# Norm factors between stages: computed on columns by token, then spread by a product with diagonals

**Trace summary.** One profiled execution on the slowest core, in us unless ns is written; L12 is line 12 of the kernel. 1 busy time (PEld: TensorE's weight loads), 2 busy tenths in 40 slices (PEclk: granted clock), 3 DMA queues, 4 the chain that ended last, 5 costly groups with the idle time before them and its releaser, 6 DMA issues.

```text
span 2099.1 us, 30779 instructions
## 1 busy us (share of the span) xinstructions
PE 2017.9 (96%) x13002; PEld 1436.1 (68%) x13002; DVE 1155.1 (55%) x1936; ACT 764.5 (36%) x1191; POOL 203.4 (10%) x187
## 2 busy tenths in 40 slices
PE   6999999999998999999999989998999999999998
PEld 3856644444443896444444438987999999999998
DVE  3844533333222765333332328988699675778983
ACT  4333211111111542111111118867555454445552
POOL 0000000000000000000000000034145100003530
PEclk9999999999999999999999999999999999999999
DMA  9889899999999868999999995463555554435552
GB/s 357 301 292 352 355 423 423 423 423 423 424 423 419 312 248 339 423 424 423 422 424 424 422 397 204 162 202 121 161 167 175 201 173 121 128 111 172 170 182 92
DMA packets 211421, 621.08 MB, mean 296 GB/s; under 512 B 16272, under 2 KB 99536, under 8 KB 161872
## 3 DMA queue, kind: packets, MB, share of 16 engines
q1 hardware_dynamic: 207152, 613.58, 75.8%
q10 hardware_dynamic: 4128, 5.49, 0.8%
HBM read 617.95 MB, written 1.08 MB: 295 GB/s over the span
## 4 chain that ended last, share of the span: by engine, by line
PE 74%; DMA 18%; DVE 4%; ACT 2%; issue 1%; SPq 1%; POOL 0%; DVEq 0%; ACTq 0%
PE bank L830 34%; PE bank L1665 14%; DMA ring<-in_moe_w_up 11%; PE bank L1674 7%; PE bank L818 3%; DMA residual<-in_moe_w_up 2%; PE bank L1644 2%; PE bank L1681 2%; DMA normed<-in_moe_w_down 1%; DMA normed<-in_moe_w_up 1%; PE bank L602 1%; PE bank L888 1%; PE bank L1175 1%; PE bank L889 1%; DMA ring<-in_w_mod 1%; PE bank L894 1%
## 5 line engine op out<-in xcount | busy, mean ns | idle before, releaser
L830 PE MATMUL bank<-normed_rounded,ring_rounded 128*128 128x256 f32 x3424 | 415.1, 283 | 0.4 <-ACT normed_rounded L950 0.3
L830 PEld LDWEIGHTS bank<-normed_rounded,ring_rounded 128*128 128x128 f32 x3424 | 410.4, 189 | 2.6 <-ACT normed_rounded L950 1.3
L1665 PE MATMUL bank<-ring,arena 128*64 128x512 f32 x1536 | 349.8, 593 | 19.0 <-DMA ring<-in_moe_w_up 19.0
L338 DVE TENSOR_TENSOR ring_rounded<-ring,ring_rounded 128x2048 fp32r<-128x2048 f32 (+1 forms) x128 | 285.5, 2273 | 69.4 <-ACT ring_rounded L329 69.4
L830 PE MATMUL bank<-arena_rounded,ring_rounded 128*128 128x256 f32 (+1 forms) x2288 | 290.5, 286 | 3.8 <-DVE arena_rounded L1478 2.0
L830 PEld LDWEIGHTS bank<-arena_rounded,ring_rounded 128*128 128x128 f32 x2288 | 279.3, 189 | 7.7 <-DVE arena_rounded L1478 2.4
L1665 PEld LDWEIGHTS bank<-ring,arena 128*64 128x64 f32 x1536 | 114.6, 137 | 239.1 <-issue 237.3
L2086 DVE TENSOR_TENSOR arena<-arena,bank 64x512 f32<-64x512 f32 x64 | 43.5, 679 | 364.9 <-ACT arena L1883 364.9
L329 ACT ACTIVATE ring_rounded<-ring 128x2048 fp32r<-128x2048 f32 (+1 forms) x128 | 226.4, 1820 | 37.5 <-DMA ring<-in_ffn_w_down 32.0
L2079 DVE SCALAR_TENSOR_TENSOR arena_rounded<-bank,arena,arena_rounded 64x512 fp32r<-64x512 f32 x128 | 96.0, 750 | 226.2 <-ACT arena_rounded L1899 224.2
L1883 ACT ACTIVATE arena<-bank 64x512 f32<-64x512 f32 x64 | 38.2, 596 | 386.6 <-PE bank L1665 386.6
(11 more groups left out here) (319 smaller groups left out, 2458.9 us busy)
## 6 DMA issues: line engine op xcount, KB each, us to landing
ring<-in_moe_w_up SPq DMA_DIRECT2D x96, 1024.0 KB, 25.2
ring<-in_moe_w_gate SPq DMA_DIRECT2D x96, 1024.0 KB, 23.9
ring<-in_moe_w_down SPq DMA_DIRECT2D x96, 1024.0 KB, 23.8
ring<-in_ffn_w_up SPq DMA_DIRECT2D x44, 1024.0 KB, 6.7
ring<-in_w_mod SPq DMA_DIRECT2D x20, 2048.0 KB, 12.9
ring<-in_ssm_w_in SPq DMA_DIRECT2D x12, 2048.0 KB, 8.1
ring<-in_ffn_w_down SPq DMA_DIRECT2D x10, 2048.0 KB, 7.9
arena<-in_moe_w_gate SPq DMA_DIRECT2D x16, 1024.0 KB, 24.0
```

The lines of the kernel that those rows point to most:

```text
L338: e.tensor_tensor(ring.rounded[slot][:, cols].bitcast(F32R), ring.slots[slot][:, cols], ring.rounded[(self.number + 1) % RING][:, cols], A ...
L830: end = e.matmul(out, lhs.bitcast(F32R), rhs.bitcast(F32R), start=start and n == 0 and k == 0, stop=stop and n == 2 and k == n_k - 1)
L1665: ends[i] = e.matmul(bank[rows, :], xt[:, n * KD // 2 + j, :], weights[:, j, :], start=n == 0 and j == 0, stop=n == 1 and j == KD // 2 - 1)
```

**Old kernel.**

- median of 3 runs: 2105.34 us
- profiled execution, its own time: 2100.91 us
- its span: 2099.1 us
- PE busy: 2017.9 us (96%)
- DVE busy: 1155.1 us (55%)
- ACT busy: 764.5 us (36%)
- chain that ended last: PE 74%, DMA 18%, DVE 4%, ACT 2%
- HBM read: 617.95 MB

**Task.**

```python
def _rmsnorm(x, g):
    xf = x.astype(jnp.float32)
    y = xf * lax.rsqrt(jnp.mean(xf * xf, axis=-1, keepdims=True) + NORM_EPS)
    return (y * g.astype(jnp.float32)).astype(x.dtype)

def _modulate(x, g, shift, scale):
    return _rmsnorm(x, g) * (1 + scale) + shift
```

**Patch.** All eight norms that stand between stages or at the end take part; the norms inside MLA, the first norm of all and "final 1" keep the old form. The squares become the stationary operand, two columns of 1/1024 the moving one, for each half of the tokens. The root and the reciprocal act on 128x4 values. Two scalings of the identity make diagonals in `rstd`, a product with a matrix of ones spreads them over the partitions, and VectorE reads the factor from PSUM.

```diff
+    def by_token_sum(self, e, squares, first, final):
+        bank, ones = self.k.banks.of("normed", self.name), self.k.mat(f"ones_{D}")[:, 0:2]
+        for t in range(NT):
+            end = e.matmul(bank[:, 2 * t:2 * t + 2], squares[:, t * P:(t + 1) * P], ones, start=first and t == 0,
+                           stop=final and t == NT - 1)
+        return end
 ...
         buf = self.buffers[n % len(self.buffers)]
+        if self.by_token:
+            return self.by_token_sum(e, buf, n == 0, final)
         return e.matmul(self.k.banks.of("root", self.name)[:, 0:self.T], self.k.mat(f"ones_{D}"), buf, start=n == 0, stop=final)
 ...
 class PooledSquares(Squares):
 ...
             w.wait_ge(*k.pool.at("added", self.name, n - 1))
-            e.matmul(bank, k.mat(f"ones_{D}"), self.total, start=True, stop=False)
+            self.by_token_sum(e, self.total, True, False)
             w.wait_ge(*k.act.at("square", self.name, n))
-            e.matmul(bank, k.mat(f"ones_{D}"), self.buffers[n % 2], start=False, stop=True
-                     ).then_inc(*k.pe.up("sums", self.name))
-            k.banks.drop("root", self.name)
+            self.by_token_sum(e, self.buffers[n % 2], False, True).then_inc(*k.pe.up("sums", self.name))
+            k.banks.drop("normed", self.name)
 ...
+    def token_root_scalar(self, e, w, name, eps=NORM_EPS):
+        w.wait_ge(*self.pe.at("sums", name))
+        e.activation(self.narrow[:, :], self.banks.of("normed", name)[:, 0:2 * NT], ACT.Sqrt, bias=eps
+                     ).then_inc(*self.act.up("root", name))
+
+    def token_root_vector(self, e, w, name):
+        w.wait_ge(*self.act.at("root", name))
+        e.reciprocal(self.narrow[:, :], self.narrow[:, :]).then_inc(*self.dve.up())
+        w.wait_ge(*self.dve.now())
+        for t in range(NT):
+            e.tensor_scalar(self.rstd[:, t * P:(t + 1) * P], self.mat("ident"), self.narrow[:, 2 * t:2 * t + 1], None, ALU.mult
+                            ).then_inc(*self.dve.up())
+        self.dve.mark("diagonals", name)
+
+    def spread_tensor(self, e, w, name):
+        w.wait_ge(*self.dve.at("diagonals", name))
+        e.matmul(self.banks.of("normed", name)[:, 0:SEQ], self.mat("ones"), self.rstd[:, 0:SEQ], start=True, stop=True
+                 ).then_inc(*self.pe.up("spread", name))
+
+    def spread_vector(self, w, name):
+        w.wait_ge(*self.pe.at("spread", name))
+        return self.banks.of("normed", name)[:, 0:SEQ]
 ...
 (experts, TensorE, at the start and at the end of the stage)
+        k.keep_warm(e, w, ("in front of", key), 6)
+        k.spread_tensor(e, w, self.norm)
         for at in (10, 11):
             self.last_steps.step_tensor(e, w, at, turn=False)
         k.meet(w, self.before)
 ...
             self.squares.tile_tensor(e, w, m, m == KD - 1)
         k.keep_warm(e, w, key, 16)
         self.more_tensor(e)
 ...
         pe.mark("end", key)
-        k.keep_warm(e, w, ("behind", key), 14)
+        k.keep_warm(e, w, ("behind", key), 6)
+        k.spread_tensor(e, w, key)
+        k.keep_warm(e, w, ("spread", key), 10)
 ...
 (ssm, and in the same way both ffn and dilated)
-        k.keep_warm(e, w, "ssm", 26)
+        k.keep_warm(e, w, "ssm", 8)
+        k.spread_tensor(e, w, "ssm out")
+        k.keep_warm(e, w, "ssm out", 10)
```

More of the change, by code:

```diff
@@ L26 @@
 SEQ = 256
+NT = SEQ // P
 CTX = 256
@@ L648, with __init__ @@
 class Squares:
-    def __init__(self, k, name, T, buffers, scale=None):
-        self.k, self.name, self.T, self.buffers, self.scale = k, name, T, buffers, scale
+    def __init__(self, k, name, T, buffers, scale=None, by_token=True):
+        self.k, self.name, self.T, self.buffers, self.scale, self.by_token = k, name, T, buffers, scale, by_token
     def square(self, e, n, value):
@@ L667, in open_tensor, with bank_key @@
         k = self.k
-        _, emptied = k.banks.next(k.act, "root", self.name)
-        k.banks.hold("root", self.name)
+        _, emptied = k.banks.next(*((k.dve, "normed") if self.by_token else (k.act, "root")), self.name)
+        k.banks.hold(self.bank_key(), self.name)
         w.wait_ge(*emptied)
+    def bank_key(self):
+        return "normed" if self.by_token else "root"
+    def by_token_sum(self, e, squares, first, final):
[4 more added lines that the diff above has]
+        return end
     def sum(self, e, n, final):
         buf = self.buffers[n % len(self.buffers)]
+        if self.by_token:
+            return self.by_token_sum(e, buf, n == 0, final)
         return e.matmul(self.k.banks.of("root", self.name)[:, 0:self.T], self.k.mat(f"ones_{D}"), buf, start=n == 0, stop=final)
@@ L682, in tile_tensor @@
             k.pe.mark("sums", self.name)
-            k.banks.drop("root", self.name)
-    def close_tensor(self):
-        self.k.banks.drop("root", self.name)
+            k.banks.drop(self.bank_key(), self.name)
 class PooledSquares(Squares):
@@ L717, in tile_tensor @@
         if final:
-            bank = k.banks.of("root", self.name)[:, 0:self.T]
             w.wait_ge(*k.pool.at("added", self.name, n - 1))
-            e.matmul(bank, k.mat(f"ones_{D}"), self.total, start=True, stop=False)
+            self.by_token_sum(e, self.total, True, False)
             w.wait_ge(*k.act.at("square", self.name, n))
-            e.matmul(bank, k.mat(f"ones_{D}"), self.buffers[n % 2], start=False, stop=True
-                     ).then_inc(*k.pe.up("sums", self.name))
-            k.banks.drop("root", self.name)
+            self.by_token_sum(e, self.buffers[n % 2], False, True).then_inc(*k.pe.up("sums", self.name))
+            k.banks.drop("normed", self.name)
 class Kernel:
@@ L747, in __init__ @@
         self.silu_cond = self.sb("silu_cond", [P, KD, 32])
+        self.narrow = self.sb("narrow", [P, 2 * NT])
         self.root_of_one, self.n_pooled = self.sb("root_of_one", [P, 8]), 0
         self.twice = self.sb("twice", [P, 2, KD])
-        self.arena_size = 17488
+        self.arena_size = 17472
         self.arena_tensor, self.arena_rounded = self.twins("arena", [P, self.arena_size])
@@ L928, in root_vector, with norm_value_vector, norm_parts_vector @@
         w.wait_ge(*self.dve.now())
-    def norm_value_vector(self, e, w, tag, k, value, gain):
-        e.scalar_tensor_tensor(value(k), self.X[:, k, 0:SEQ], gain[:, k:k + 1], self.rstd[:, 0:SEQ], ALU.mult, ALU.mult
+    def token_root_scalar(self, e, w, name, eps=NORM_EPS):
[17 more added lines that the diff above has]
+        return self.banks.of("normed", name)[:, 0:SEQ]
+    def norm_value_vector(self, e, w, tag, k, value, gain, rstd):
+        e.scalar_tensor_tensor(value(k), self.X[:, k, 0:SEQ], gain[:, k:k + 1], rstd, ALU.mult, ALU.mult
                                ).then_inc(*self.dve.up(tag, "value", k))
-    def norm_parts_vector(self, e, w, tag, value, gain, high, low, chunk=None):
+    def norm_parts_vector(self, e, w, tag, value, gain, high, low, rstd, chunk=None):
         def lower(k):
@@ L940, in norm_parts_vector @@
         for k in range(KD):
-            self.norm_value_vector(e, w, tag, k, value, gain)
+            self.norm_value_vector(e, w, tag, k, value, gain, rstd)
             if chunk and k % 2 and k > 1:
@@ L955, in norm_tiles, with modulated_parts_vector @@
         return lambda part, k: (self.dve.at(tag, "low", k) if part else self.act.at(tag, "high", k))
-    def modulated_parts_vector(self, e, w, tag, layer, T, high, low, chunk=None):
+    def modulated_parts_vector(self, e, w, tag, layer, T, high, low, rstd, chunk=None):
         halves = [(c, slice(c * SEQ, (c + 1) * SEQ)) for c in range(T // SEQ)]
@@ L969, in modulated_parts_vector @@
                 e.scalar_tensor_tensor(self.A[:, k, cols], self.X[:, k, cols], self.gain[:, layer, 0, k, c:c + 1],
-                                       self.rstd[:, cols], ALU.mult, ALU.mult).then_inc(*self.dve.up(tag, "value", k, c))
+                                       rstd[:, cols], ALU.mult, ALU.mult).then_inc(*self.dve.up(tag, "value", k, c))
             if chunk and k % 2 and k > 1:
@@ L1369, in scalar @@
             self.squares.square_scalar(e, w, m, k.X[:, m, 0:SEQ], dve.at("mla y", m))
-        k.root_scalar(e, w, "mla out", SEQ)
+        k.token_root_scalar(e, w, "mla out")
         act.mark("end", "mla")
@@ L1506, in vector @@
             k.gated_vector(e, w, "mla y", m, SEQ, 0, 2)
-        k.root_vector(e, w, "mla out", SEQ)
+        k.token_root_vector(e, w, "mla out")
         dve.mark("end", "mla")
@@ L1574, in __init__ @@
             self.halves[n].area = area
-        self.key = ("moe", layer)
+        self.key, self.norm = ("moe", layer), "conv out" if layer else "mla out"
     def open_areas(self):
@@ L1920, in scalar @@
         first.round_piece_scalar(e, w, 0)
-        k.root_scalar(e, w, ("moe", layer), SEQ, eps=eps)
+        k.token_root_scalar(e, w, key, eps)
         first.round_piece_scalar(e, w, 1)
@@ L1931, in vector @@
         k.meet(w, self.before)
+        rstd = k.spread_vector(w, self.norm)
```

(57 more changed lines are left out.)

**Effect.** New time over old: 1.0198, so slower.

The changed kernel takes 2148.32 us, median of 4 runs (2143.4 to 2151.3), against 2104.75 us for the kernel before: 1.0198 times, 95% interval 1.0178 to 1.0218, or 43.6 us slower. The profiled execution took 2149.11 us.

A forecast was written before the change was run, and what follows sets the result against it. The prediction took the serial norm chains, the routers' chain of waits and TensorE's work at the expert ends to set the time: -2 + 3.5 + 2 + 1.5 = +5 us, 2110.3 us, range 2102 to 2117.

The forecast's parts named there:

- the sum: Whole kernel: -2 us (second block), +3.5 (routers), +2 (expert ends), +1.5 (clock) make +5 us, 2110.3 us.
- The four ends of the second block: Norm ends where only the norm chain is waited for: about 1.7 us against 2.2, saving 0.5 us each, 2 us.
- The two routers: In front of the logits: six warm products and the spread delay modulation about 1.75 us each, 3.5 us lost.
- the 0.15 us for a short product: Expert ends: 32 short sums at the logits' 0.15 us each take 4.2 to 4.8 us instead of 3.72.
- The two expert ends: Short sums, then 22 warm products before the spread: it ends some 1 us later each, 2 us lost.
- the term for the clock: Behind the thin sums of the expert ends: a clock dip, as after the thin logits (0.66), counted at 1.5 us.

**Why the prediction was wrong.**

The prediction was 2110.3 us, 5 us slower, with a range up to 2117; measured were 2148.32 us, 43.6 us slower. The direction was right, and the sum lacked its largest term: it had nothing for the PSUM bank in which the factor now lies.

**The main cause, missing from the sum.** The prediction priced instructions (sums, root, reciprocal, scalings, spread, warm products) and took the place where the factor lies for free. The factor used to lie in SBUF, and the PSUM bank of the sums was empty as soon as ScalarE had read it, 0.4 us behind the sums. In the changed kernel the factor lies in that bank itself, which is called empty only when VectorE has finished all multiplications and the subtractions behind them. The program hands out the banks in turn and had this one back at the last sum; in four of the stages that follow, an early product got it and stood still for 9.1, 8.5, 6.1 and 5.1 us, 28.8 us in all, although its operands lay ready. With the bank kept out of the turn at those four ends, and everything else of the change in place, the kernel took 2110.94 us, 37.4 us less (36.8 us by the ratios to the kernel before, measured beside each). With the old norm, old sums and old warm products, but the bank released as late as in the change, the kernel took 2142.48 us, 36.1 us more than the kernel before. The one shows that most of the loss goes when the bank is not handed out while it is still in use, the other that the late release alone is enough for most of it.

**What the waits cost beyond their length.** Behind each wait the granted clock was low, 0.50 from 715 to 720 us in conv, which is the lower of TensorE's two levels (1.2 of 2.4 GHz), and products came 0.21 us apart instead of 0.12. This lasted from the first product behind the wait to 720.8, 1308.0, 1557.1 and 1949.7 us, some 17.6 us over the four stages, of which 0.09/0.21, about 7.5 us, is lost. With the bank kept out at the four ends these products came 0.12 us apart from the start, at 1.00. 28.8 + 7.5 = 36.3 us, close to the 37.4 us that the run gave back. The Trainium skill, "TensorE: Matmul & The Clock Gate", section "A second HAM failure mode: psum-queue depth-cycling", describes a kernel that cycles through PSUM banks, idles briefly and often between its groups of products and loses throughput to the clock. The trace here agrees in that a clock of 0.50 followed the idle time, but here it was four single waits of 5.1 to 9.1 us, not many short ones.

**Why the wait could not just be left out.** The stalled product writes into the bank from which VectorE still reads the factor, so it has to wait or get another bank. The Trainium skill, "PSUM — Partial Sum Buffer", section "PSUM bank collisions raise a hardware error", says to guard PSUM by bank and quadrant of partitions (by bank, more simply) and not by address. By that rule a product into other columns of the bank would have to wait too; no run here shows a collision.

**The four ends of the second block, forecast to save 0.5 us each.** Right, in the changed kernel: from the start of the last sum to the first multiplication 2.94 us became 2.43 behind ssm, and 2.44 or 2.45 at the other three. But behind ssm and dilated the time gained was followed by waits of 6.1 and 5.1 us.

**The two routers, forecast to lose 1.75 us each.** The mechanism was right: the modulation started 1.6 us behind the end of the sums, not at once. The price was too high: the logits of the first router took 3.76 us instead of 4.90, both at a clock of 1.00, because more of their tiles were ready (ScalarE had begun them 2.8 us ahead instead of 0.7), and gave part of it back. So the 0.15 us for a short product, which the forecast for the sums took from these logits, held a wait for ScalarE; without it the short products came 0.117 us apart. From the end of the sums to the first expert product, 20.3 and 21.3 us became 20.9 and 23.9 in the changed kernel, and 22.1 and 20.9 with the bank kept out at four ends: 3.2 and 1.4 us for both routers together, where 3.5 were forecast. These are single traces, and part of the 1.4 is luck: in the kernel before, the second router's logits took 5.70 us, at a clock of 0.52 from 800 to 805 us, and with the bank kept out the clock there was 1.00.

**The two expert ends, forecast to lose 2 us and 1.5 us of clock.** The mechanism was right and the term for the clock too small. With the bank kept out at four ends, the time from the first square to the next stage's first product grew from 8.7 and 9.0 us to 13.5 and 10.8, 6.6 us together. The clock did fall, to 0.66 and 0.50 at the first of these ends, where the kernel before had 1.00; there the 32 short sums took 6.07 us and 22 warm products 5.04, while at the second the sums took 3.73 us, no more than the wide ones before (3.72). The size moves from trace to trace with the stretch in which the clock is low: with the bank kept out everywhere it was 10.2 and 12.2 us, and with the bank kept out at four ends and most warm products behind the spread 11.6 and 13.2, so the loss was 4.7 to 7.1 us for both ends. Moving most of the warm products behind the spread changed nothing in the time (2110.89 against 2110.94 us): the first real product stands behind all 32 in any order.

**The rest of the sum.** With the bank waits gone the change costs 5.2 us (1.0014 to 1.0032 times), and the prediction had +5. That is partly luck: the routers came out cheaper (1.4 instead of 3.5 us) and the expert ends dearer (6.6 instead of 3.5). In that run 0.5 us were saved at three ends (at the last one the spread ran at a low clock, 1.22 us, and nothing was saved); the parts then add up to 6.5 us, and the interval of the ratio reaches from 2.9 to 6.7 us. How the 5.2 us divide is read from single traces and not shown by a run; nor did a run change the four ends of the second block alone.

**What to carry to other kernels.**

When an intermediate moves from SBUF to PSUM, count the life of its bank, not only the instructions: write down when the bank goes back to the allocator, who takes it next in the turn, and what must have ended by then. A bank that another engine still reads should stay out of the turn until then, but only where that is needed (kept out everywhere, the kernel took 2116.74 us instead of 2110.94). A narrow reciprocal is cheap (0.18 us against 1.75), but here a norm chain shortened by 0.5 us was worth less than one stalled product (5.1 to 9.1 us).

**What was unexpected of the hardware.**

TensorE was marked busy without a break while it did two-column sums, and still its granted clock fell: 5.00 us busy of 5 and 0.70 from 695 to 700 us, 0.61 in the next 5 us; with sums of 256 columns at the same place it stayed at 1.00. In all five traces with two-column sums (the changed kernel and four variants of it) the clock fell during these sums or right behind them, at both expert ends. In the two traces with wide sums it did not: in the kernel before it stayed up, and in the kernel before with its bank released late it fell only in the wait that followed. That the few columns are the cause is not shown by a run that changes them alone. With the clock mostly up (1.00 from 1270 to 1275 us, 0.69 in the next 5, at the second expert end with the bank kept out at four ends) the 32 two-column records took 3.73 us, 0.117 us each, about what a product of 256 columns takes in a stream (0.12 us behind the waits, once the clock was up): fewer columns gave no time back.
